# Another order for the attention steps and a fixed bank for the Q projection in a two-layer streaming encoder

## The chip, the cores and the metric

One Trainium2 chip, all 8 cores. Each core runs the same program on its own data: two prompt sequences of 2048 frames and one short sample stream. The metric is device time in microseconds of the slowest core. Engines: PE is TensorE (matmul), DVE is VectorE, ACT is ScalarE, POOL is GpSimd, SP is the queue that issues most of the DMAs.

## What is computed

Layer 0 is differential attention with four heads beside a gated MLP, out of one input projection and into one output projection; layer 1 is a convolution module. Cut to what the change touches:

```python
z = einsum('btd,de->bte', rmsnorm(x), w_in)            # 1024 -> 3584
q, k, v, g_a, u_b, v_b, g_b = split(z, 7 * 512)
# two softmax maps per head (c = 0, 1), bias and chunk-causal mask
w = softmax(q1 k1 / 8 + bias) - lam * softmax(q2 k2 / 8 + bias)
o = rmsnorm(w @ v) * 0.8
out_a = o * silu(g_a)
zv = layernorm(gelu(v_b))                              # per group of 128
out_b = gelu(u_b) * (tril(w_s) @ zv + b_s) * silu(g_b)
y = x + concat(out_a, out_b) @ w_out                   # then layer 1
```

## The kernel before

The 16 tiles of 128 frames of each sequence are taken in pairs: 16 groups of two tiles, and at the end one sample tile. For a group the program runs attention and gates of tile 0, then of tile 1 (`emit_rest`), then layer 1 for both (`l1_group`). The input projections of the next pair are laid into the end of layer 1.

Every operation is put on its engine's list in the order in which Python emits it (`S.add`), each engine runs its list strictly in that order, and semaphores are derived from the keys that an operation reads and writes. So an operation that waits holds up all that was emitted after it on its engine. PSUM banks are keys too: a matmul that writes a bank waits until the last readers of that bank are done. There are eight banks: pA and pB (projections, handed out in turn by `next_pbank`), pT (transposes), pS0, pS1 and pM (scores, in turn), pO0 and pO1 (attention output).

The steps of a tile in layer 0:

- **A1** projects K, V and Q (`proj(1)`, `proj(2)`, `proj(0)`, eight matmuls of 512 columns each, L449). K is copied out by ACT (L467) and by DVE (L468), V by ACT (L474) and DVE (L475), Q by ACT (L481). Then PE transposes Q and K (`trqk`, L486) and DVE copies the result (L489, L490). With two banks in turn, K and Q of a tile share one.
- **QK(h, c)** makes the scores of head h, map c, in blocks of four key tiles (L575, L577), and ACT takes their exponential (L580). **PV(h, c)** multiplies with V (L595). **POST(h)** divides and subtracts on DVE (L602, L603, L605, L606) and sums squares on ACT (L607). **FIN** normalises (POOL, then DVE L612, L613) and multiplies with the gate on POOL (L614).
- **G0 to G4b** are the gates and the MLP. G0, G1, G2, G3 project (L449) and leave a tanh or two copies on ACT (L418; L423, L424) and multiplications on DVE (L419) and POOL (L425, L426); G1b and G2b finish a GELU (ACT L430, DVE L431); G2c and G2d are the layer norm (DVE L513, L515, L518; POOL L514, L519, L520; then DVE L525, POOL L526, L527, DVE L528); G4 is the position mixing on PE (L545) and G4b its gate (DVE L552 four times, POOL L553).
- **O0** transposes the gated result (L620; DVE L623), multiplies with the output weights (L630) and adds to x on DVE (L633). For tile 0 it is held back (`pending`) and emitted within the steps of tile 1, followed by the start of layer 1's norm (`l1_norm_a`: ACT L389, POOL, DVE L391). For tile 1 it stands at the start of `l1_group`, behind the first transposes of layer 1 (L400, DVE L403).

The order of a tile before: G0, QK0, QK1, **G1**, PV0, QK2, **G2**, PV1, (held O0), POST0, **G1b**, QK3, PV2, **G2b**, QK4, PV3, **G2c**, POST1, QK5, **G2d**, PV4, QK6, **G3**, PV5, POST2, **G4**, QK7, PV6, **G4b**, PV7, POST3, FIN. (QKn and PVn count the eight pairs of head and map.)

At the end of layer 1, A1 of the next tile 0 stands behind the first half of the layer norm (`p2_norm(0)`: DVE L815, POOL L818, ACT L821 and L822, DVE L825, POOL L828), A1 of the next tile 1 behind the second half, and then comes `p2_tail` with the last projection (L840), whose weights (wo1c) SP fetches after it has issued the stores of K and V.

Of the kernel before, what the change touches and what calls it, by code (L numbers as in the profile page):

```python
# [146 lines left out]
def build_program(n_prompt_tiles=NTILE, do_sample=True, nseq=2):  # L147
# [101 lines left out]
    pS = [ps("pS0", [128, 512], F32), ps("pS1", [128, 512], F32)]  # L249
# [48 lines left out]
    if "bias" not in _skip:  # L298
# [12 lines left out]
        for h in range(4):  # L311
            pbank = pA if h % 2 == 0 else pB
            pk = "pA" if h % 2 == 0 else "pB"
# [58 lines left out]
    def next_pbank():  # L372
        b = state["pbank"]
        state["pbank"] = 1 - b
        return (pA, "pA") if b == 0 else (pB, "pB")
# [57 lines left out]
    def l0_parts(xslot, ti, sample, seq, par):  # L433
# [6 lines left out]
        SGA, SGB, ZU, ZVB = gates[:, 0, :], gates[:, 1, :], gates[:, 2, :], gates[:, 3, :]  # L440
        ntk = ti + 1

        def proj(j):
            pb, pk = next_pbank()

            def mm(e):
                ins = None
                for dt in range(8):
                    ins = e.matmul(pb[:, :], XT[:, dt, :], w0[:, dt, j * 512:(j + 1) * 512], start=(dt == 0), stop=(dt == 7))  # L449
                return ins  # L450
            S.add("pe", mm, r=[XTK, ("w0", j)], w=[pk])
            return pb, pk
# [12 lines left out]
        def A1():  # L465
            pb, pk = proj(1)
            S.add("act", lambda e, pb=pb: e.activation(out=T[:, 0, :], in_=pb[:, :], func=AF.Copy), r=[pk], w=[("T", 0)])  # L467
            S.add("dve", lambda e, pb=pb: e.tensor_copy(qkb[:, 512:1024], pb[:, :]), r=[pk], w=["kb"])  # L468
            if sample:
                dma("sp", kso_d.ap(), T[0:16, 0, :], r=[("T", 0)])  # L470
            else:
                dma("sp", ko_d.ap()[seq, ti * 128:(ti + 1) * 128, :], T[:, 0, :], r=[("T", 0)])
            pb, pk = proj(2)
            S.add("act", lambda e, pb=pb: e.activation(out=T[:, 1, :], in_=pb[:, :], func=AF.Copy), r=[pk], w=[("T", 1)])  # L474
            S.add("dve", lambda e, pb=pb: e.tensor_copy(VA[:, ti, :, 0:128], pb[:, :].rearrange("p (h d) -> p h d", h=4)), r=[pk], w=[("VA", ti)])  # L475
            if sample:
                dma("sp", vso_d.ap(), T[0:16, 1, :], r=[("T", 1)])
            else:
                dma("sp", vo_d.ap()[seq, ti * 128:(ti + 1) * 128, :], T[:, 1, :], r=[("T", 1)])
            pb, pk = proj(0)  # L480
            S.add("act", lambda e, pb=pb: e.activation(out=qkb[:, 0:512], in_=pb[:, :], func=AF.Copy), r=[pk], w=["qb"])  # L481

            def trqk(e):
                ins = None
                for a in range(8):
                    ins = e.transpose(pT_[:, a * 128:(a + 1) * 128], qkb[:, a * 128:(a + 1) * 128], idb[:, :])  # L486
                return ins
            S.add("pe", trqk, r=["qb", "kb", "idb"], w=["pT"])
            S.add("dve", lambda e: e.tensor_copy(QT, pT_[:, 0:512].rearrange("p (h t) -> p h t", h=4)), r=["pT"], w=[QTK])  # L489
            S.add("dve", lambda e: e.tensor_copy(KT[:, :, ti * 128:(ti + 1) * 128], pT_[:, 512:1024].rearrange("p (h t) -> p h t", h=4)), r=["pT"], w=[("KT", ti)])  # L490
# [66 lines left out]
        def QK(h, c):  # L557
            ptb = (2 * h + c) % 2
            ptk = ("PT", ptb)
            for g0 in range(0, ntk, 4):  # L560
                g1 = min(ntk, g0 + 4)
                sbk = state["sbank"]
                state["sbank"] = (sbk + 1) % 3
                psb, psk = pS3[sbk]

                def qk(e, g0=g0, g1=g1, psb=psb):
                    ins = None
                    for j in range(g0, g1):
                        near = None
                        if j == ti:  # L570
                            near = (8 if sample else 0) + h
                        elif j == ti - 1:
                            near = 4 + h
                        o = psb[:, (j - g0) * 128:(j - g0 + 1) * 128]
                        ins = e.matmul(o, KT[c * 64:(c + 1) * 64, h, j * 128:(j + 1) * 128], QT[c * 64:(c + 1) * 64, h, :], start=True, stop=(near is None))  # L575
                        if near is not None:
                            ins = e.matmul(o, idb[:, :], BT[:, near, :], start=False, stop=True)  # L577
                    return ins
                S.add("pe", qk, r=[QTK, "idb"] + [("KT", j) for j in range(g0, g1)] + [("BT", k) for k in range(12)], w=[psk])
                S.add("act", lambda e, g0=g0, g1=g1, psb=psb: e.activation(out=PT[:, ptb, g0 * 128:g1 * 128], in_=psb[:, 0:(g1 - g0) * 128], func=AF.Exp, scale=0.125), r=[psk], w=[ptk])  # L580

        def PV(h, c):
            ptb = (2 * h + c) % 2
            ptk = ("PT", ptb)
            if c == 0:
                ob = state["obank"]
                state["obank"] = 1 - ob
                hc_state[h] = ob
            ob = hc_state[h]
            po, pok = pO[ob], "pO%d" % ob  # L590

            def pv(e):
                ins = None
                for j in range(ntk):
                    ins = e.matmul(po[:, c * 130:(c + 1) * 130], PT[:, ptb, j * 128:(j + 1) * 128], VA[:, j, h, :], start=(j == 0), stop=(j == ntk - 1))  # L595
                return ins
            S.add("pe", pv, r=[ptk, "VAc", "VAc2"] + [("VA", j) for j in range(ntk)], w=[pok])
# [47 lines left out]
        return {"A": [A0, A0b, A1], "G": [G0, G1, G2, G1b, G2b, G2c, G2d, G3, G4, G4b], "H": H, "O": [O0]}

    def emit_A(parts):
        for p in parts:
# [3 lines left out]
    def emit_rest(parts, after_first_O=None):  # L652
        pending = None
        for p in parts:
            H, G = list(p["H"]), list(p["G"])
            G.pop(0)()
            for n, f in enumerate(H):
                f()
                if n == 4 and pending is not None:
                    pending()  # L660
                    pending = None
                    if after_first_O is not None:
                        after_first_O()
                        after_first_O = None
                if n % 2 == 1 and G:
                    G.pop(0)()
            while G:
                G.pop(0)()
            if pending is not None:
                pending()  # L670
            pending = p["O"][0]
        return pending
# [372 lines left out]
```

How the kernel before makes its waits and increments, by code:

```python
        def run(ename, eng):  # L124
            waited = {}
            for op in self.ops[ename]:
                for d in sorted(op.deps, key=lambda d: d.val):
                    k = id(d.sem)
                    if waited.get(k, 0) < d.val:
                        eng.wait_ge(d.sem, d.val)
                        waited[k] = d.val
                if op.fn is None:
                    continue
                ins = op.fn(eng)
                if op.dma:
                    ins.then_inc(op.sem, 16)
                elif op.needed:
                    ins.then_inc(op.sem, 1)
```

## Time and profile before

| | us |
|---|---|
| median of 2 runs | 4017.03 (4016.6 to 4017.46) |
| the profiled execution | 4029.55 |
| its span, first to last instruction of the slowest core (core 5) | 4028.0 |
| spans of the eight cores | 3977.1 to 4028.0 |
| busy: PE, DVE, ACT, POOL | 2548.4, 1143.1, 1103.9, 1047.9 |

All rows are of core 5. A row of a timeline gives the start, the duration, the engine, the line, the operation and its operands with buffer numbers left out, and in brackets the idle time of that engine just before, with what ended it. "x8" joins eight instructions in a row.

### The profile page before, as it was taken

How to read it: one execution, taken by the hardware profiler on the slowest of the kernel's cores; microseconds unless marked ns; L12 is line 12 of the kernel's file. 1: busy time of each engine (PE TensorE's matmuls, PEld its weight loads, DVE VectorE, ACT ScalarE, POOL GpSimd, SP SyncE). 2: the span in 40 equal slices, each digit the busy share in tenths (PEclk: the TensorE clock that was granted, in tenths of full speed). 3: DMA queues.
4: the chain of work that ended last, by engine and by line, in shares of the span. 5: the costliest groups of instructions: out<-in, count | busy, mean ns of one | idle time of the engine just before them, and what ended most of it. 6: DMA issues, size and time to landing. Idle time of an engine off the chain costs nothing.

```text
span 4028.0 us, 78404 instructions; the slowest of 8 cores (3977.1 to 4028.0 us)
## 1 busy us (share of the span) xinstructions
PE 2548.4 (63%) x30272; PEld 1683.0 (42%) x30272; DVE 1143.1 (28%) x2328; ACT 1103.9 (27%) x2457; POOL 1047.9 (26%) x1344
## 2 busy tenths in 40 slices
PE   0056676666676677767657676676776766777163
PEld 0025353444444454544424253545354444555142
DVE  0032423233332323232232423232323223222221
ACT  0021313232322424143212222231423233241131
POOL 1122322223222322222232322232322222222311
PEclk9988877787878787877868687878877787878566
DMA  9821112121201011110111111111211120211411
GB/s 131 136 73 49 68 49 69 48 69 39 79 24 56 38 54 64 49 69 27 55 53 54 47 58 59 54 64 49 69 49 69 33 82 3 70 38 51 70 32 61
DMA packets 109727, 232.40 MB, mean 58 GB/s; under 512 B 46525, under 2 KB 64605, under 8 KB 109361
## 3 DMA queue, kind: packets, MB, share of 16 engines
q1 hardware_dynamic: 60129, 205.37, 15.3%
q0 software_dynamic: 49232, 22.02, 4.8%
q8 instruction: 245, 4.01, 0.4%
q14 instruction: 121, 0.99, 0.1%
HBM read 206.18 MB, written 43.26 MB: 62 GB/s over the span
## 4 chain that ended last, share of the span: by engine, by line
PE 48%; ACT 13%; issue 12%; DVE 11%; DMA 8%; POOL 5%; SPq 1%; DVEq 1%; ACTq 1%; POOLq 0%
PE pB L746 7%; PE pS L746 6%; PE pA L449 5%; PE pB L449 4%; PE pA L719 4%; PE pS L719 3%; PE pO L595 3%; DMA wo1c<-wo1s_scr 3%; ACT PT L580 2%; PE pA L630 2%; PE pS L575 2%; PE pA L840 2%; ACT T L821 2%; PE pB L630 2%; PE pB L719 2%
## 5 line engine op out<-in xcount | busy, mean ns | idle before, releaser
L449 PE MATMUL pA<-w,xnT 128*128 128x512 bf16 x928 | 315.6, 501 | 100.5 <-DVE qkb L468 83.1
L724 POOL TENSOR_TENSOR dgc<-blk,wdwT 128x992 bf16<-128x992 f32 x136 | 265.6, 1962 | 398.4 <-PE pB L746 204.1
L449 PE MATMUL pB<-w,xnT 128*128 128x512 bf16 x920 | 305.9, 492 | 56.2 <-DVE qkb L468 52.1
L746 PE MATMUL pB<-uT,dgc 32*32 32x256 bf16 (+1 forms) x8432 | 277.8, 292 | 58.9 <-DVE PT L737 55.1
L595 PE MATMUL pO<-VA,PT 128*128 128x130 bf16 x2312 | 236.7, 266 | 80.9 <-ACT PT L580 80.6
L575 PE MATMUL pS<-qT,KT 64*128 64x128 bf16 x1562 | 202.5, 252 | 119.7 <-ACT PT L580 117.1
L746 PEld LDWEIGHTS pB<-uT,dgc 32*32 32x32 bf16 x8432 | 232.6, 101 | 100.3 <-issue 73.5
L746 PE MATMUL pS<-uT,dgc 32*32 32x256 bf16 (+1 forms) x8432 | 242.4, 268 | 36.5 <-DVE PT L737 32.5
L580 ACT ACTIVATE PT<-pS 128x512 bf16<-128x512 f32 (+3 forms) x454 | 241.2, 534 | 42.6 <-PE pS L575 12.5
L595 PEld LDWEIGHTS pO<-VA,PT 128*128 128x128 bf16 x2312 | 199.4, 122 | 127.4 <-issue 116.4
L746 PEld LDWEIGHTS pS<-uT,dgc 32*32 32x32 bf16 x8432 | 210.7, 92 | 64.6 <-issue 51.7
L449 PEld LDWEIGHTS pA<-w,xnT 128*128 128x128 bf16 x928 | 110.4, 124 | 258.9 <-issue 219.9
L719 PE MATMUL pS<-PT,w1c 128*128 128x256 bf16 (+1 forms) x1632 | 184.7, 270 | 39.3 <-ACT ysq L753 39.3
L378 POOL TENSOR_SCALAR stt<-stt 128x1 f32<-128x1 f32 (+1 forms) x132 | 25.4, 192 | 678.0 <-ACT xs L389 337.8
L719 PE MATMUL pA<-PT,w1c 128*128 128x256 bf16 (+1 forms) x1088 | 153.6, 304 | 70.0 <-ACT ysq L753 44.8
L575 PEld LDWEIGHTS pS<-qT,KT 64*128 64x128 bf16 x1562 | 117.6, 107 | 184.4 <-issue 162.9
L449 PEld LDWEIGHTS pB<-w,xnT 128*128 128x128 bf16 x920 | 106.7, 121 | 201.3 <-issue 155.3
L719 PEld LDWEIGHTS pS<-PT,w1c 128*128 128x128 bf16 x1632 | 153.0, 98 | 68.5 <-issue 51.9
L818 POOL TENSOR_TENSOR T<-T,PT 128x256 f32<-128x256 f32 (+1 forms) x136 | 108.7, 827 | 238.8 <-DVE T L815 238.8
L840 PE MATMUL pA<-wo1c,yb 128*128 128x256 bf16 x528 | 88.2, 338 | 110.1 <-POOL yb L828 38.8
L752 ACT ACTIVATE yb<-pB,cols 128x256 bf16<-128x256 f32 (+1 forms) x68 | 31.9, 469 | 459.3 <-PE pB L746 459.3
L719 PEld LDWEIGHTS pA<-PT,w1c 128*128 128x128 bf16 x1088 | 111.8, 109 | 108.5 <-issue 86.6
(193 smaller groups left out, 4048.4 us busy)
## 6 DMA issues: line engine op xcount, KB each, us to landing
w1c<-w1s_scr SPq DMA_DIRECT2D x136, 768.0 KB, 4.4
wo1c<-wo1s_scr SPq DMA_DIRECT2D x68, 512.0 KB, 4.4
xg<-x SPq DMA_DIRECT2D x32, 512.0 KB, 4.8
y<-T SPq DMA_DIRECT2D x32, 512.0 KB, 3.0
ko<-T SPq DMA_DIRECT2D x32, 256.0 KB, 2.1
vo<-T SPq DMA_DIRECT2D x32, 256.0 KB, 2.3
w<-w_in POOLq DMA_DIRECT2D x7, 1024.0 KB, 37.0
w1c<-w_in POOLq DMA_DIRECT2D x24, 256.0 KB, 12.7
```

The costliest lines, as they stand in the source:

```text
L449: ins = e.matmul(pb[:, :], XT[:, dt, :], w0[:, dt, j * 512:(j + 1) * 512], start=(dt == 0), stop=(dt == 7))
L575: ins = e.matmul(o, KT[c * 64:(c + 1) * 64, h, j * 128:(j + 1) * 128], QT[c * 64:(c + 1) * 64, h, :], start=True, stop=(near is None))
L580: S.add("act", lambda e, g0=g0, g1=g1, psb=psb: e.activation(out=PT[:, ptb, g0 * 128:g1 * 128], in_=psb[:, 0:(g1 - g0) * 128], func=AF.Exp ...
L595: ins = e.matmul(po[:, c * 130:(c + 1) * 130], PT[:, ptb, j * 128:(j + 1) * 128], VA[:, j, h, :], start=(j == 0), stop=(j == ntk - 1))
L630: ins = e.matmul(pb[:, :], XT[:, et, :], wo0[:, et, j * 512:(j + 1) * 512], start=(et == 0), stop=(et == 7))
L719: ins = e.matmul(dst, wv[:, dt, s_, :], XN[:, dt, 0:Tn], start=(dt == 0), stop=(dt == 7))
L724: S.add("pool", lambda e: e.tensor_tensor(dgc[:, c % 2, :, :], blk31[:, :].unsqueeze(1).to_broadcast([128, 31, 32]), wdwT[:, c, :].unsquee ...
L746: ins = e.matmul(pc[32 * b:32 * b + 32, 0:Tn], dgc[32 * b:32 * b + 32, c % 2, w_, :], uT[32 * b:32 * b + 32, c, w_:w_ + Tn], start=(w_ == ...
L752: S.add("act", lambda e: e.activation(out=yb[:, c, 0:Tn], in_=pc[:, 0:Tn], func=AF.Identity, bias=cols[:, 2, c:c + 1]), r=[pck, ("cols", 2 ...
L818: S.add("pool", lambda e, t1=t1: e.tensor_tensor(t1, t1, R_, ALU.mult), r=[k1, ("PT", 0)], w=[k1])
L821: S.add("act", lambda e, c=c, t1=t1, t2=t2: e.activation(out=t2, in_=t1, func=AF.Tanh, scale=cols[:, 3, c:c + 1], bias=cols[:, 4, c:c + 1] ...
L840: ins = e.matmul(pb[:, k * 256:(k + 1) * 256], yb[:, ct, k * 128:(k + 1) * 128], wv[:, ct, :], start=(ct == 0), stop=(ct == 7))
```

## The change

Two things. `proj` takes a bank, and the projection of Q always writes pS0 and no longer pA or pB in turn. And the steps are kept as eight triples (next QK, PV, POST), and `emit_rest` puts one gate step between the QK and the PV of every triple; the held O0 comes after the QK of the second triple, ahead of the gate step.

The order of a tile now: G0, QK0, QK1, **G1**, PV0, QK2, (held O0), **G2**, PV1, POST0, QK3, **G1b**, PV2, QK4, **G2b**, PV3, POST1, QK5, **G2c**, PV4, QK6, **G2d**, PV5, POST2, QK7, **G3**, PV6, **G4**, PV7, POST3, FIN, **G4b**.

```diff
-        def proj(j):
-            pb, pk = next_pbank()
+        def proj(j, bank=None):
+            pb, pk = next_pbank() if bank is None else bank
...
-            pb, pk = proj(0)
+            pb, pk = proj(0, bank=(pS[0], "pS0"))
...
-        H = []
-        H.append(lambda: QK(0, 0))
+        Hs = {"first": (lambda: QK(0, 0)), "steps": [], "fin": FIN}
         for n, (h, c) in enumerate(hcs):
-            if n + 1 < 8:
-                H.append(lambda n=n: QK(*hcs[n + 1]))
-            H.append(lambda h=h, c=c: PV(h, c))
-            if c == 1:
-                H.append(lambda h=h: POST(h))
-        H.append(FIN)
+            pre = (lambda n=n: QK(*hcs[n + 1])) if n + 1 < 8 else None
+            post = (lambda h=h: POST(h)) if c == 1 else None
+            Hs["steps"].append((pre, (lambda h=h, c=c: PV(h, c)), post))
...
             G.pop(0)()
-            for n, f in enumerate(H):
-                f()
-                if n == 4 and pending is not None:
+            Hs["first"]()
+            for n, (pre, pv, post) in enumerate(Hs["steps"]):
+                if pre is not None:
+                    pre()
+                if n == 1 and pending is not None:
                     pending()
                     pending = None
                     if after_first_O is not None:
                         after_first_O()
                         after_first_O = None
-                if n % 2 == 1 and G:
+                if G:
                     G.pop(0)()
+                pv()
+                if post is not None:
+                    post()
+            Hs["fin"]()
             while G:
                 G.pop(0)()
```

PE in tile 1 of the first pair (two key tiles), from QK2 on. L449 is G2, L595 is PV1, L620 and L630 are the held O0 of tile 0. Before:

```order
L575 MATMUL pS<-qT,KT 128x128
L577 MATMUL pS<-BT,idb 128x128
L449 MATMUL pB<-w,xnT 128x512 x8
L595 MATMUL pO<-VA,PT 128x130 x2
L620 MATMUL pT<-idb,xs 128x128 x8
L630 MATMUL pA<-wo,xnT 128x512 x8
L630 MATMUL pB<-wo,xnT 128x512 x8
```

Now:

```order
L575 MATMUL pS<-qT,KT 128x128
L577 MATMUL pS<-BT,idb 128x128
L620 MATMUL pT<-idb,xs 128x128 x8
L630 MATMUL pB<-wo,xnT 128x512 x8
L630 MATMUL pA<-wo,xnT 128x512 x8
L449 MATMUL pB<-w,xnT 128x512 x8
L595 MATMUL pO<-VA,PT 128x130 x2
```

The held O0 moved ahead of G2 and PV1.

DVE in the same tile, around POST1 (L602 to L606) and the layer norm of G2c (L513 to L518) and G2d (L525, L528). Before:

```order
L431 SCALAR_TENSOR_TENSOR T<-T 128x512
L513 TENSOR_REDUCE stt<-T 128x4
L515 TENSOR_REDUCE stt<-T 128x4
L518 SCALAR_TENSOR_TENSOR stt<-stt 128x4
L602 RECIPROCAL stt<-pO 128x2
L603 TENSOR_TENSOR stt<-stt 128x1
L605 TENSOR_SCALAR T<-pO,stt 128x128
L606 SCALAR_TENSOR_TENSOR T<-pO,stt,T 128x128
L525 TENSOR_SCALAR T<-T,stt 128x128 x4
L528 CAST gates<-T 128x512
```

Now:

```order
L431 SCALAR_TENSOR_TENSOR T<-T 128x512
L602 RECIPROCAL stt<-pO 128x2
L603 TENSOR_TENSOR stt<-stt 128x1
L605 TENSOR_SCALAR T<-pO,stt 128x128
L606 SCALAR_TENSOR_TENSOR T<-pO,stt,T 128x128
L513 TENSOR_REDUCE stt<-T 128x4
L515 TENSOR_REDUCE stt<-T 128x4
L518 SCALAR_TENSOR_TENSOR stt<-stt 128x4
L525 TENSOR_SCALAR T<-T,stt 128x128 x4
L528 CAST gates<-T 128x512
```

POST1 stands ahead of the layer norm's sums, directly behind the second GELU's L431.

DVE at the end of the same tile and the start of layer 1 (L612 and L613 are FIN, L552 is G4b, L403 is layer 1's first norm, L623 is O0). Before:

```order
L552 SCALAR_TENSOR_TENSOR T<-pB,bsT,gates 128x128 x4
L602 RECIPROCAL stt<-pO 128x2
L603 TENSOR_TENSOR stt<-stt 128x1
L605 TENSOR_SCALAR T<-pO,stt 128x128
L606 SCALAR_TENSOR_TENSOR T<-pO,stt,T 128x128
L612 TENSOR_TENSOR T<-T,stt 128x512
L613 TENSOR_TENSOR T<-T,subgb 128x512
L403 TENSOR_TENSOR PT<-pT,cols 128x8x128
```

Now:

```order
L419 SCALAR_TENSOR_TENSOR gates<-T,pA 128x512
L602 RECIPROCAL stt<-pO 128x2
L603 TENSOR_TENSOR stt<-stt 128x1
L605 TENSOR_SCALAR T<-pO,stt 128x128
L606 SCALAR_TENSOR_TENSOR T<-pO,stt,T 128x128
L612 TENSOR_TENSOR T<-T,stt 128x512
L613 TENSOR_TENSOR T<-T,subgb 128x512
L552 SCALAR_TENSOR_TENSOR T<-pB,bsT,gates 128x128 x4
L403 TENSOR_TENSOR PT<-pT,cols 128x8x128
```

G4b's four operations stood ahead of POST3 and now stand behind FIN; the gate L419 of G3 now stands directly ahead of POST3.

## Rows read from the trace of the kernel before

**Rows 1.** The page, its first line.
```profile
span 4028.0 us, 78404 instructions; the slowest of 8 cores (3977.1 to 4028.0 us)
```

**Rows 2.** Line L468 (DVE's copy of K): who waited for it, us in total, times.
```profile
  PE pA L449: 83.1, 15
  PE pB L449: 52.1, 15
```

**Rows 3.** Timeline of all engines, end of layer 1 of group 10 (counted from 0).
```profile
2613.61 0.59 ACT L474 ACTIVATE T<-pB 128x512 f32<-128x512 f32 x1
...
2613.81 0.69 DVE L468 CAST qkb<-pA 128x512 bf16<-128x512 f32 x1
...
2614.64 3.57 PE L449 MATMUL pA<-w,xnT 128*128 128x512 bf16 x8 [5.58 <-DVE qkb L468]
...
2618.31 0.60 ACT L481 ACTIVATE qkb<-pA 128x512 bf16<-128x512 f32 x1 [4.12 <-PE pA L449]
...
2619.05 1.01 PE L486 MATMUL pT<-idb,qkb 128*128 128x128 bf16 x8 [0.84 <-ACT qkb L481]
...
2629.27 12.71 SPq L256 DMA_DIRECT2D wo1c<-wo1s_scr  x4
...
2631.35 0.61 PE L486 MATMUL pT<-idb,qkb 128*128 128x128 bf16 x8 [0.84 <-ACT qkb L481]
...
2635.20 3.57 PE L840 MATMUL pA<-wo1c,yb 128*128 128x256 bf16 x16 [3.24 <-issue]
```

**Rows 4.** Timeline of PE, tile 1 of the next group (8 key tiles), us 2687 to 2703.
```profile
2687.76 1.89 PE L449 MATMUL pB<-w,xnT 128*128 128x512 bf16 x8
2689.49 0.62 PE L595 MATMUL pO<-VA,PT 128*128 128x130 bf16 x8
...
2693.22 1.89 PE L630 MATMUL pB<-wo,xnT 128*128 128x512 bf16 x8
...
2702.53 0.48 PE L575 MATMUL pS<-qT,KT 64*128 64x128 bf16 x3 [5.67 <-ACT PT L580]
```

**Rows 5.** Timeline of ACT, the same stretch.
```profile
2696.07 1.06 ACT L389 ACTIVATE yb<-xg 128x1024 bf16<-128x1024 f32 x1 [5.23 <-DVE xg L633]
...
2700.98 0.31 ACT L607 ACTIVATE junk<-T 128x128 bf16<-128x128 f32 x1 [3.76 <-DVE T L606]
...
2701.29 0.61 ACT L430 ACTIVATE T<-T 128x512 f32<-128x512 f32 x1
```

**Rows 6.** Timeline of DVE, second half of the same tile and start of layer 1.
```profile
2703.70 0.69 DVE L431 SCALAR_TENSOR_TENSOR T<-T 128x512 f32<-128x512 f32 x1 [1.00 <-ACT T L430]
...
2706.47 0.16 DVE L518 SCALAR_TENSOR_TENSOR stt<-stt 128x4 f32<-128x4 f32 x1
...
2708.29 1.71 DVE L525 TENSOR_SCALAR T<-T,stt 128x128 f32<-128x128 f32 x4 [0.35 <-POOL stt L520]
2712.92 0.43 DVE L528 CAST gates<-T 128x512 bf16<-128x512 f32 x1 [2.92 <-POOL T L527]
...
2715.80 1.71 DVE L552 SCALAR_TENSOR_TENSOR T<-pB,bsT,gates 128x128 f32<-128x128 f32 x4
...
2723.43 1.22 DVE L403 TENSOR_TENSOR PT<-pT,cols 128x1024 bf16<-128x1024 bf16 x1
```

**Rows 7.** Timeline of PE, end of the same tile and start of layer 1.
```profile
2717.70 0.61 PE L595 MATMUL pO<-VA,PT 128*128 128x130 bf16 x8 [2.40 <-ACT PT L580]
...
2725.06 1.01 PE L620 MATMUL pT<-idb,xs 128*128 128x128 bf16 x8 [6.30 <-POOL uT L695]
```

**Rows 8.** Timeline of all engines, tile 0 of group 8 (one key tile), us 2026 to 2043.
```profile
2028.54 1.04 POOL L514 TENSOR_TENSOR T<-T 128x512 f32<-128x512 f32 x1 [1.67 <-DVE T L431]
...
2040.96 1.15 POOL L553 TENSOR_TENSOR xs<-T,gates 128x512 bf16<-128x512 f32 x1 [4.16 <-DVE stt L602]
2041.00 1.13 DVE L603 TENSOR_TENSOR stt<-stt 128x1 f32<-128x1 f32 x1
```

**Rows 9.** Line L603, all instructions: duration ns least, median, most.
```profile
L603 DVE TENSOR_TENSOR stt<-stt x132: 158/160/1132, 253.2 to 3894.5; 128x1 f32<-128x1 f32 x132
```

More of the change, by code:

```diff
@@ L635, in l0_parts @@
         hcs = [(h, c) for h in range(4) for c in range(2)]
-        H = []
-        H.append(lambda: QK(0, 0))
+        Hs = {"first": (lambda: QK(0, 0)), "steps": [], "fin": FIN}
         for n, (h, c) in enumerate(hcs):
-            if n + 1 < 8:
-                H.append(lambda n=n: QK(*hcs[n + 1]))
-            H.append(lambda h=h, c=c: PV(h, c))
-            if c == 1:
-                H.append(lambda h=h: POST(h))
-        H.append(FIN)
-        return {"A": [A0, A0b, A1], "G": [G0, G1, G2, G1b, G2b, G2c, G2d, G3, G4, G4b], "H": H, "O": [O0]}
+            pre = (lambda n=n: QK(*hcs[n + 1])) if n + 1 < 8 else None
+            post = (lambda h=h: POST(h)) if c == 1 else None
+            Hs["steps"].append((pre, (lambda h=h, c=c: PV(h, c)), post))
+        return {"A": [A0, A0b, A1], "G": [G0, G1, G2, G1b, G2b, G2c, G2d, G3, G4, G4b], "H": Hs, "O": [O0]}
     def emit_A(parts):
@@ L654, in emit_rest @@
         for p in parts:
-            H, G = list(p["H"]), list(p["G"])
+            Hs, G = p["H"], list(p["G"])
             G.pop(0)()
-            for n, f in enumerate(H):
-                f()
-                if n == 4 and pending is not None:
+            Hs["first"]()
[3 more added lines that the diff above has]
+                if n == 1 and pending is not None:
                     pending()
```

## Prediction

> **What bounds the kernel now.** I first read the span [rows 1]: core 5 needs 4028.0 us, and the profiled execution as a whole took 4029.55, 1.55 more for what lies around the span. No engine is busy for two thirds of it. So the time is in waits between engines that each run their list in order, and the question is not what becomes cheaper but which wait ends last.
>
> Next I read who waits for DVE's copy of K [rows 2]. PE waits for it 15 times before a matmul into pA, 5.54 us each, and 15 times before one into pB, 3.47 us each. Fifteen is the number of groups that have a successor: one wait per tile whose projections are laid into layer 1's end. The timeline of one such end [rows 3] shows the pattern, and the reader should follow it by the clock. K's copy on DVE ends at 2613.81 + 0.69 = 2614.50. Only then does PE start Q's eight matmuls (2614.64, after 5.58 us of idleness), because K and Q share the bank. They take 3.57 us; ACT copies Q at 2618.31; PE transposes at 2619.05. Behind the transposes stands the second half of the layer norm, and with it everything up to the fetch of wo1c at 2629.27 and the last projection at 2635.20.
>
> Then I read a tile 1 in its first half [rows 4, 5]. After the held O0 (its last matmuls at 2693.22, 1.89 us) PE has a few score blocks to do and then stands still for 5.67 us until 2702.53, waiting for an exponential. ACT's list says why: the square for layer 1's norm (L389) waits 5.23 us for O0's sum, POST0's L607 waits another 3.76, and the exponentials stand behind both. Last I read the end of the tile [rows 6, 7]: PV7 waits 2.40 us for an exponential, and O0 of tile 1 starts at 2725.06 after 6.30 us of idleness, in which DVE and POOL finish the normalisation.
>
> **Part A, the bank.** With pS0, Q's matmuls no longer wait for K's copy; they run in the idle time before it. The wait does not vanish: the transposes need K's copy as well, so the stall moves from the projection to the transposes. They can start when both copies are there. K's copy ends at 2614.50. Q's copy on ACT follows V's, which starts at 2613.61; it would end near 2614.8. Adding the 0.14 that lies between K's copy and the matmul in [rows 3], the transposes start at about 2614.85 instead of 2619.05: 4.2 us earlier, about Q's 3.57 us and ACT's 0.60. All that stands behind on DVE, POOL, ACT and SP shifts with it.
>
> Tile 1 of the same pair would by itself gain something again (its transposes are at 2631.35). I count that as nothing, because the last projection waits for wo1c, which SP fetches behind the stores of K and V, and those shift by 4.2 us only: 2635.20 becomes 2631.0. If the fetch were not the last wait, up to 2.6 us more per group would show (1.89 us for eight matmuls at their quicker pace [rows 4] and about 0.7 for the copy). The sum takes 15 groups times 4.2, so 63 us saved; the bounds are 54 (3.6 us, Q's matmuls alone) and 102 (6.8 us).
>
> **Part B, the early O0.** In tile 1, O0 and the norm's square are emitted ahead of G2 and PV1. O0 then ends earlier by what these take: from 2687.76 to the end of PV1 at 2690.11, 2.35 us [rows 4]. On ACT the exponentials of QK3 also pass G1b's tanh, 0.61 us [rows 5], of which I count 0.55, since neighbours overlap a little. G2 and PV1 now run while DVE, ACT and POOL work on the norm, so the stall of 5.67 us becomes about 2.8. I take 2.9 us for each of 16 pairs: 46 us. The lower bound is 1.2 us (PV1 and the tanh, if O0 must wait for the previous tile's late gate, part C); the upper 4.8, if G2's eight matmuls go at 3.57 us as Q's did [rows 3] plus PV1 and the tanh.
>
> **Part C, the late G4b.** At the tile's end DVE now has four operations of G4b between FIN and layer 1's L403: 1.71 us [rows 6]. They ran before PV7's end until now, hidden. POOL's product L553 (1.15 us, [rows 8]) follows them. L403 starts at 2723.43; with the four ahead of it, they end at 2725.14, L553 at about 2726.4, and O0 starts near 2726.7 instead of 2725.06 [rows 7]. That is 1.65 us for the last tile of each group and for the sample tile, 17 times: 28 us lost. In tile 0 of a pair O0 is held back long enough to hide it, except in the shortest tiles; bounds 1.2 (only the product late) to 2.9 us (1.71 and 1.15 both in full), 20 to 49 us.
>
> **Part D, POST and the layer norm change places.** POST1 now stands ahead of G2c. That lets QK5's exponentials start earlier by up to the 2.2 us from L431's end (2704.39) to L518's end (2706.63) [rows 6]. But G2c now comes after POST1 and one score step later, and G2d's L528, which waits for two POOL products, now stands ahead of POST2. Before, L528 came 8.5 us after L431's end (at 2712.92). Now POST1 (1.3 us, from L518's end to L525 less the 0.35 wait) comes first, then the sums (2.2), then POOL's small steps, which POST1 used to cover (1.3 and 0.35, so 1.7), and the 4.6 from L525 to L528: 9.8, so L528 and POST2 behind it are up to 1.3 us late, and L431 itself stands behind one step's exponentials more. I estimate 0.6 to 1.9 us where the tile is short; where it has 11 or more key tiles, PE's own work covers that, and G3's projection now fills part of the wait ahead of PV7. G3's gate on DVE ahead of POST3 costs short tiles another 0.6. I take 0.3 us lost per tile over 33 tiles, 10 us; bounds 0.7 us gained to 1.9 lost, 23 gained to 63 lost.
>
> **Part E, a collision.** L603, a DVE operation with both inputs in SBUF, takes 0.16 us at the median and 1.13 at most [rows 9]; the long one starts 0.04 us after POOL's L553 and ends with it [rows 8]. In the new order L603 of POST1 comes right behind L431, and L431 is what starts POOL's L514 of 1.04 us [rows 8]. So where PV3 is done by then, L603 lasts until L514 ends: about 0.65 us more than the 0.4 that L602 and L603 need. I count it in two of three tiles on the path: 33 times 0.65 times two thirds, 14 us lost; bounds 0 and 32 us (0.97 each time).
>
> The Trainium skill, "SBUF — State Buffer", section "Who interferes with whom", says that a DVE instruction with two SBUF inputs contends with a GpSimd instruction that reads SBUF, whoever comes second waiting for the whole instruction. [Rows 8] agree, 1.13 us beside 1.15. By that rule alone part E would be at its upper end, 32 us, and the total 18 us worse.
>
> **The sum.** Saved 63 and 46, lost 28, 10 and 14: 57 us. From 4029.55 that gives 3972.5, a factor of 0.9859; on the median of 4017.03, **3960 us**, 1.4% faster.
>
> **Rivals.** *Faster by over 2%.* G3 between QK7 and PV6 covers the wait before PV7 (2.40 us in [rows 7]) in most tiles, and D turns into a gain: A 63, B 46, C 28 lost, D 23 gained, 1.0 us of the wait ahead of PV7 regained in 33 tiles, E 14 lost: 123 us, 3894. For it speaks that the projection is the only large piece of PE work that can be moved, against it that PV7 waits on a chain through L528, which came later. It passes 2% once D and E together cost nothing. 20 in 100 for about that, and my forecast's own upper end adds 8.
>
> *The attention steps give everything back, only the bank stays.* B is eaten by C, D at half its upper bound (32) and E: 63 + 46 - 28 - 32 - 14 = 35 us, 3982. For it speaks that short tiles are bound by the DVE and POOL chain and not by PE. 24 in 100.
>
> *Slower.* L528 ahead of POST2 is the one place where a chain that was beside the path now blocks it. Since G3 no longer stands ahead of PV5, a short tile can reach POST2 when L525 has only begun, and then waits until L528's end, 5.1 us (2708.29 to 2713.35 in [rows 6]). If nothing covered that, every tile would lose it: 33 times 5.1 is 168 us; with 63 and 46 saved and 28 and 14 lost, 101 us slower, 4118. From 2.0 us per tile on the change gains nothing. Against it: QK7, G3 (1.89 to 3.57 us) and PV6 stand there for PE to do. 5 in 100 for over 2% slower.
>
> *The bank does nothing*, because the transposes wait for a later copy or the fetch of wo1c does not move: 46 - 28 - 10 - 14, no change, 4023. SP's fetch stands behind the store of V, which waits for ACT's L474, and that shifts; so 3 in 100.
>
> My forecast holds the other 48 in 100, of which 8 lie beyond 2%; its own range is 3930 to 3985. A difference of 2% is about what a measurement of this kernel can tell from no change. That makes 28 in 100 for faster, 67 for within 2%, 5 for slower. The range of 3905 to 4000 leaves out the strongest gain and the losses.
>
> **What would show it right or wrong.** L468's two rows among PE's waits before L449 must be gone, and a wait of about 4 us before L486 must stand there; wo1c's fetch must follow the first L486 as before but the group's end come 4.2 us sooner. The wait before QK3 or QK4 in tile 1 must shrink from 5.67 to about 2.8 us. The idle time before L620 at a tile 1's end must grow to about 8 us. L603's mean must rise and many of its instances end with L514. The forecast is wrong if PE's wait before PV7 or L545 grows by more than 2 us per tile (then L528 decides), or if A's gain is found again as idle time before L840.

## The result: 0.6% slower, and the profile after

| | before | after |
|---|---|---|
| median, us | 4017.7 (10 runs, 4007.5 to 4034.7) | 4043.9 (11 runs, 4035.7 to 4047.5) |
| ratio to before, 95% interval | 1 | 1.0060 [1.0046, 1.0075] |

The forecast was 3960 us, and the result lies outside its range. By the 2% bound it is no change; the interval says slower. The page of the changed kernel, beside [rows 1]:

```profile
span 4044.2 us, 78472 instructions; the slowest of 8 cores (4018.9 to 4044.2 us)
...
PE 2572.7 (64%) x30272; PEld 1704.7 (42%) x30272; DVE 1167.3 (29%) x2328; ACT 1098.2 (27%) x2457; POOL 1052.8 (26%) x1344
```

The same number of instructions on each engine as before, but PE and DVE are each 24 us longer busy. PE's waits (time in total, times, longest):

```profile
PE pT L620 <- POOL uT L697: 111.9, 14, 8.5
...
PE pO L595 <- ACT PT L580: 90.7, 45, 4.6
...
PE pT L486 <- ACT qkb L481: 89.6, 33, 4.5
...
PE pA L842 <- DMA wo1c<-wo1s_scr: 68.6, 24, 6.5
...
PE pA L449 <- DVE T L552: 13.8, 14, 1.9
```

The two L468 rows of [rows 2] are gone and the wait stands before L486, as forecast. (Behind line 636 the changed kernel's lines are two higher: L842 was L840.) The last row is new: a projection waits for the gate G4b. The end of layer 1 in group 10, PE's timeline, beside [rows 3]:

```profile
2621.96 1.01 PE L486 MATMUL pT<-idb,qkb 128*128 128x128 bf16 x8 [4.21 <-ACT qkb L481]
2622.77 3.62 PE L449 MATMUL pA<-w,xnT 128*128 128x512 bf16 x8
...
2631.85 0.61 PE L486 MATMUL pT<-idb,qkb 128*128 128x128 bf16 x8 [1.47 <-ACT qkb L481]
2636.92 3.36 PE L842 MATMUL pA<-wo1c,yb 128*128 128x256 bf16 x15 [4.46 <-issue]
```

The stall of 4.21 us stands where forecast. From the second transposes to the projection it is 5.07 us, 3.85 before: the second tile's own gain is waited away there.

Now the end of a tile, tile 0 of group 11, all engines in order of time. L595 at 2671.86 is PV5, L449 is G3, L602 to L607 are POST2, L595 at 2681.49 is PV7:

```profile
2671.86 0.97 PE L595 MATMUL pO<-VA,PT 128*128 128x130 bf16 x7
...
2673.45 1.71 DVE L525 TENSOR_SCALAR T<-T,stt 128x128 f32<-128x128 f32 x4 [1.66 <-POOL stt L520]
2674.03 3.62 PE L449 MATMUL pB<-w,xnT 128*128 128x512 bf16 x8
...
2678.08 0.43 DVE L528 CAST gates<-T 128x512 bf16<-128x512 f32 x1 [2.92 <-POOL T L527]
2678.43 0.16 DVE L602 RECIPROCAL stt<-pO 128x2 f32<-128x2 f32 x1
...
2679.87 0.31 ACT L607 ACTIVATE junk<-T 128x128 bf16<-128x128 f32 x1 [7.11 <-DVE T L606]
2680.09 0.19 ACT L607 ACTIVATION_READ_ACCUMULATOR junk<-T 128x1 f32 x1
2680.18 0.58 ACT L580 ACTIVATE PT<-pM 128x512 bf16<-128x512 f32 x1
...
2681.49 0.56 PE L595 MATMUL pO<-VA,PT 128*128 128x130 bf16 x7 [2.45 <-ACT PT L580]
```

PV5 ended at 2672.83, and POST2's first operation ran 5.6 us later, because G2d's L525 and L528 stand ahead of it on DVE and wait for POOL. QK7's exponential on ACT stands behind POST2's square, and PV7 behind the exponential. The same tile in the kernel before, PV5, L528, POST2's first operation and PV7:

```profile
2673.95 0.43 DVE L528 CAST gates<-T 128x512 bf16<-128x512 f32 x1 [2.92 <-POOL T L527]
2674.33 0.87 PE L595 MATMUL pO<-VA,PT 128*128 128x130 bf16 x7
...
2675.94 0.16 DVE L602 RECIPROCAL stt<-pO 128x2 f32<-128x2 f32 x1
...
2679.00 0.92 PE L595 MATMUL pO<-VA,PT 128*128 128x130 bf16 x7 [2.26 <-ACT PT L580]
```

There L528 stands ahead of POST2 as well, but G3's projection stands ahead of PV5, so POST2 runs only 0.7 us behind PV5. PV7 waits 2.26 us all the same: in the changed kernel G3's 3.62 us fill a part of the way from PV5 to PV7, but POST2 comes 4.9 us later. Over the 33 tiles POST2 starts 1.54 us behind PV5 on average before and 4.17 after; PE's wait ahead of PV7 is 45.5 us in all before and 42.9 after. ACT's wait for L606, before and after:

```profile
ACT junk L607 <- DVE T L606: 372.1, 131, 6.0
```

```profile
ACT junk L607 <- DVE T L606: 451.9, 132, 8.9
```

80 us more, in a row that the prediction had not named among its signs. L603, beside [rows 8, 9], in the same tile, DVE and POOL:

```profile
2668.15 1.04 POOL L514 TENSOR_TENSOR T<-T 128x512 f32<-128x512 f32 x1 [3.09 <-DVE stt L602]
2668.19 1.01 DVE L603 TENSOR_TENSOR stt<-stt 128x1 f32<-128x1 f32 x1
```

It starts 0.04 us behind POOL's product and ends with it. Counted in the timelines, 50 of 132 last over 0.4 us (11 before), and all 132 together 62.5 us (29.7). Of the 50, 33 stand in POST1, one in every tile, and end with L514; the other 17 stand in POST0 and end with POOL's L426.

Two kernels were compared stage by stage: the time between marks on the instruction starts, mean over the 15 groups with a predecessor, as difference to the kernel before. "Projections" runs from layer 1's statistics to the first transposes (L486), "layer 1's end" to the first matmul with wo1c, "tile 0" and "tile 1" each to its FIN (L612), "last O0" to O0 behind tile 1. "Whole group" runs from one layer 1's statistics to the next and so holds the rest of layer 1 too.

| us per group | projections | layer 1's end | tile 0 | tile 1 | last O0 | whole group |
|---|---|---|---|---|---|---|
| after | -3.99 | -0.36 | +1.71 | +2.60 | +1.62 | +1.58 |

The bank's 4 us are there, the 1.62 of part C too. What was not forecast is 4.3 us more in the two tiles, where a gain was expected. (Below, a median takes in the runs in which one die was granted a lower clock, a ratio leaves them out, microseconds saved or lost are differences of ratios times 4017 us, and the trace of one run, the cut G4b, is read on core 3, since cores 4 to 7 were granted a clock of 0.77 there and the others 0.79.)

### The profile page after: what moved, and what is told of

Read it like the earlier page. It is cut to its first block, busy times and chain, and to the rows that moved or that the text cites. A ratio compares the mean times of both kernels' runs of the same rounds, so it can differ in the third digit from the quotient of the medians.

```text
span 4044.2 us, 78472 instructions; the slowest of 8 cores (4018.9 to 4044.2 us)
## 1 busy us (share of the span) xinstructions
PE 2572.7 (64%) x30272; PEld 1704.7 (42%) x30272; DVE 1167.3 (29%) x2328; ACT 1098.2 (27%) x2457; POOL 1052.8 (26%) x1344
## 4 chain that ended last, share of the span: by engine, by line
PE 41%; issue 14%; DVE 13%; ACT 13%; DMA 8%; POOL 7%; SPq 1%; DVEq 1%; ACTq 1%; POOLq 0%
PE pB L748 7%; PE pS L748 6%; PE pA L721 4%; PE pS L721 3%; DMA wo1c<-wo1s_scr 3%; PE pA L449 3%; PE pB L449 2%; ACT PT L580 2%; PE pA L842 2%; PE pA L630 2%; ACT T L823 2%; PE pO L595 2%; PE pB L630 2%; POOL stt L379 2%; PE pB L721 2%
## 5 line engine op out<-in xcount | busy, mean ns | idle before, releaser
L449 PE MATMUL pA<-w,xnT 128*128 128x512 bf16 x792 | 293.3, 537 | 35.1 <-DVE gates L419 16.8
L595 PE MATMUL pO<-VA,PT 128*128 128x130 bf16 x2312 | 243.7, 271 | 90.8 <-ACT PT L580 90.7
L575 PE MATMUL pS<-qT,KT 64*128 64x128 bf16 x1562 | 211.3, 261 | 116.2 <-ACT PT L580 113.6
L449 PE MATMUL pB<-w,xnT 128*128 128x512 bf16 x792 | 260.1, 488 | 7.6 <-DVE stt L602 7.3
L595 PEld LDWEIGHTS pO<-VA,PT 128*128 128x128 bf16 x2312 | 205.6, 125 | 137.7 <-issue 127.4
L842 PE MATMUL pA<-wo1c,yb 128*128 128x256 bf16 x528 | 98.3, 364 | 126.4 <-DMA wo1c<-wo1s_scr 68.6
L449 PEld LDWEIGHTS pA<-w,xnT 128*128 128x128 bf16 x792 | 97.9, 129 | 171.9 <-issue 148.2
L607 ACT ACTIVATE junk<-T 128x128 bf16<-128x128 f32 x132 | 41.0, 310 | 451.9 <-DVE T L606 451.9
L575 PE MATMUL pM<-qT,KT 64*128 64x128 bf16 x750 | 113.2, 261 | 74.0 <-ACT PT L580 73.1
L732 DVE SCALAR_TENSOR_TENSOR uT<-T,pS 128x256 bf16<-128x256 f32 (+1 forms) x68 | 28.1, 414 | 450.5 <-ACT T L731 444.1
```

Source lines behind the costliest of these rows:

```text
L607: S.add("act", lambda e: e.activation(out=junk[:, 0:128], in_=oh_, func=AF.Square, accum_out=stt[:, 36 + h:37 + h]), r=[("T", 5)], w=[("os ...
L842: ins = e.matmul(pb[:, k * 256:(k + 1) * 256], yb[:, ct, k * 128:(k + 1) * 128], wv[:, ct, :], start=(ct == 0), stop=(ct == 7))
```

## The experiments

Every run against the kernel before, on the same chip. "O0" is the mean time from tile 0's FIN to the held O0's first transpose. The stages are worked out as above.

| kernel | median, us | ratio, 95% interval | tile 0 | tile 1 | last O0 | group | O0 |
|---|---|---|---|---|---|---|---|
| before | | 1 | | | | | 8.38 |
| after | 4043.9 | 1.0060 [1.0046, 1.0075] | +1.71 | +2.60 | +1.62 | +1.58 | 8.72 |
| bank only | 3960.4 | 0.9876 [0.9822, 0.9930] | -0.19 | -0.24 | 0 | -4.57 | 8.17 |
| order only | 4110.0 | 1.0239 [1.0173, 1.0305] | +0.62 | +2.40 | +1.63 | +4.54 | 8.49 |
| POST2 first | 4005.1 | 0.9978 [0.9953, 1.0003] | -0.78 | +1.28 | +1.62 | -1.61 | 8.92 |
| one input | 4014.1 | 0.9969 [0.9934, 1.0005] | +1.33 | +0.58 | +1.63 | -1.14 | 8.40 |
| both | 3970.6 | 0.9876 [0.9845, 0.9907] | -0.86 | -0.26 | +1.62 | -3.64 | 8.66 |
| cut G4b | 4004.1 | 0.9956 [0.9924, 0.9989] | +1.04 | -0.04 | +1.11 | -1.49 | 6.43 |
| all three | 3911.4 | 0.9699 [0.9640, 0.9758] | -0.83 | -2.76 | +1.11 | -6.83 | 6.16 |
| G4b ahead of POST3 | 4071.5 | 1.0107 [1.0035, 1.0180] | +3.75 | +1.98 | 0 | +1.35 | 6.03 |
| sums early | 3992.6 | 0.9891 [0.9827, 0.9954] | +1.41 | -0.01 | 0 | -2.85 | 6.00 |
| early O0 only | 3993.7 | 0.9937 [0.9912, 0.9962] | +0.43 | -1.70 | 0 | -1.58 | 5.65 |
| early O0, one input | 3980.8 | 0.9909 [0.9877, 0.9942] | +0.73 | -2.09 | 0 | -0.89 | 5.93 |

### The two halves of the change

The bank only, on the kernel before:

```diff
...
-            pb, pk = proj(0)
+            pb, pk = proj(0, bank=(pS[0], "pS0"))
```

> The kernel before with the pinned bank of Q's projection as its only edit. My theory after reading the changed kernel's trace is that this part is worth what was forecast: the first transposes (L486) stand 4.0 us sooner in each of the 15 groups with a successor, and the fetch of wo1c takes the second tile's own gain of 2.4 us back, so 15 x 4.1 = 61 us saved: about 3957 us, ratio 0.985. Rival: the 4 us only turn up because the new order of the attention steps gives them room, and alone they come back as idle time ahead of layer 1's first exponentials: 4000 to 4018 us. Wait to look at: K's L468 ahead of L449 gone among PE's waits, a wait for Q's copy ahead of L486 in its place.

The order only: the same edit undone in the kernel after.

> The changed kernel with Q's projection back in the rotating banks, so that the new order of the attention steps acts alone. My theory: the order costs what the bank gives and a little more, so the time is that of the changed kernel plus about 61 us: 4100 to 4110 us, ratio 1.02 against the kernel before. Rival: the order is neutral, as forecast (46 saved, 52 lost), and the two parts hinder one another: 4010 to 4050 us.

Measured 3960.4 and 4110.0. The two theories held: the halves act separately (0.9876 times 1.0239 is 1.011, after 1.006, within the intervals). The bank is worth its forecast within its interval, and the order, forecast at a loss of 6 us, costs some 2%. PE's timeline of the bank only, end of layer 1 in group 10:

```profile
2564.10 1.01 PE L486 MATMUL pT<-idb,qkb 128*128 128x128 bf16 x8 [4.20 <-ACT qkb L481]
...
2573.99 0.61 PE L486 MATMUL pT<-idb,qkb 128*128 128x128 bf16 x8 [1.45 <-ACT qkb L481]
2578.49 3.57 PE L840 MATMUL pA<-wo1c,yb 128*128 128x256 bf16 x16 [3.90 <-issue]
```

### L528 ahead of POST2, and the collision

```diff
-                if G:
+                if G and n != 5:
                     G.pop(0)()
                 pv()
                 if post is not None:
                     post()
+                if n == 5:
+                    G.pop(0)()
```

> The changed kernel with G2d's step (L528 among its operations on DVE) behind PV5 and POST2 instead of ahead of them. Theory that L528 blocks POST2: L602 of POST2 no longer follows L528 by 0.35 us but starts when PV5 ends; ACT's wait for L607 falls from 451.9 us towards the 372.1 of the kernel before, the exponentials of QK7 and PV7 come up to 2 us sooner in each of 33 tiles: 3980 to 4020 us, 24 to 64 below the changed kernel. Rival: what is late is the chain to L528 itself (sums one score step later), which G3 and L552 and the held O0 wait for in any case, so POST2 first only moves the wait to PV7's neighbours or to the end of the tile: 4035 to 4050 us.

4005.1 us: 33 us below the changed kernel (1.0060 - 0.9978, times 4017). The theory held, near its small end. Tile 0 of group 11 in this run, beside the fence above:

```profile
2633.71 0.96 PE L595 MATMUL pO<-VA,PT 128*128 128x130 bf16 x7
...
2634.78 0.17 DVE L602 RECIPROCAL stt<-pO 128x2 f32<-128x2 f32 x1 [1.35 <-PE pO L595]
...
2636.53 0.58 ACT L580 ACTIVATE PT<-pM 128x512 bf16<-128x512 f32 x1
...
2640.67 0.43 DVE L528 CAST gates<-T 128x512 bf16<-128x512 f32 x1 [2.92 <-POOL T L527]
...
2641.24 0.38 PE L545 MATMUL pA<-gates,wmT 128*128 128x128 bf16 x4 [0.99 <-DVE gates L528]
2641.46 0.56 PE L595 MATMUL pO<-VA,PT 128*128 128x130 bf16 x7
```

POST2 starts 0.1 us behind PV5, PV7 (last row) waits for nothing, and in exchange G4's matmuls wait 0.99 us for L528. ACT's wait for L606 fell to 364.0 us, PE's ahead of the PVs from 90.7 to 47.9: its 42.9 us ahead of PV7 are gone. Since the kernel before had 45.5 us there, with G3 ahead of PV5, a part of the 33 us may be won over its order too; POST2 ahead of G2d was not tried on the kernel before.

L603 with one input in SBUF, on the changed kernel:

```diff
-e.tensor_tensor(stt[:, 33:34], stt[:, 33:34], NLAM, ALU.mult)
+e.tensor_scalar(stt[:, 33:34], stt[:, 33:34], NLAM, None, ALU.mult)
```

> The changed kernel with L603 taking its factor as a scalar operand instead of as a second input tile; the arithmetic is the same. In the changed kernel 50 of the 132 L603 last over 0.4 us and all of them together 62.5 us, against 11 and 29.7 before. Theory E: the long ones are DVE waiting for a product on POOL; with one input they fall to the 0.16 us of the others, 62.5 - 21 = 41 us less on DVE, most of it ahead of an exponential that PE waits for: 20 to 40 us below the changed kernel, 4005 to 4025 us. Rival: only tile 1's POST0 and POST1 stand on the path, or the one-input form waits for POOL just the same: 4035 to 4050 us.

4014.1 us, 37 us below the changed kernel. The theory held. L603 of this run:

```profile
L603 DVE TENSOR_SCALAR stt<-stt x132: 212/214/217, 249.5 to 3876.1; 128x1 f32<-128x1 f32 x132
```

None of the 132 is long any more. The Trainium skill, "SBUF — State Buffer", section "Who interferes with whom", says that a DVE instruction with at most one SBUF input, outside the modes that take both ports, does not contend with GpSimd: the row agrees, 217 ns at most where the two-input form reached 1016.

Both mends together:

> The changed kernel with both mends: G2d behind POST2, and L603 with a scalar operand. Against the kernel before, a group of the changed kernel lasts 1.58 us longer; the first mend alone took 3.19 us off it, the second alone 2.72. Theory that the two are separate losses: they add up, 5.9 us off each of 15 groups, 88 us below the changed kernel: 3950 to 3970 us, about the time of the bank alone, so that the early O0 just pays for the late G4b. Rival: both shorten the one wait ahead of POST2's squares, and together they give little more than one of them: 3990 to 4010 us.

3970.6 us, ratio 0.9876, as the bank only: the theory held, the losses are separate. The traces agree. From the start of PV3 to the start of PV7, a stretch with the same matmuls in every kernel, a tile lasts 15.62 us before (mean of 33) and 1.67 us longer in the changed kernel; with POST2 first 0.58 of this is left, with one input 0.92, and with both the stretch is 0.27 us shorter than before. But this left no gain for the early O0.

### The early O0 and the late G4b

The early O0 only, on the kernel before, and then with the one-input L603 (in its expectation the bracket on 4 of 7 instructions is a slip and means nothing):

```diff
-                if n == 4 and pending is not None:
+                if n == 3 and pending is not None:
```

> The kernel before with the held O0 emitted one place sooner, ahead of G2 and PV1, and nothing else moved: part B alone, with G4b, the sums and POST1 in their old places. As forecast it saves 2.9 us for each of 16 pairs, 46 us: about 3971 us, ratio 0.9885. Rival: O0 waits for the normalised output of the tile before it, or the exponentials behind its sum are late all the same, and only what QK3's exponentials pass (G1b's tanh, 0.6 us) is won: 4000 to 4015 us. A third: G2 behind the norm's square delays the gate's whole chain, and the short tiles lose at their end what they win here: 4018 to 4040 us.

> The early O0 alone (4 of the 7 instructions in its tile's wait as forecast, G4b in its old place), with L603 taking a scalar operand. The early O0 alone made 1.58 us a group where 2.9 had been forecast, and the long L603 went from 11 to 30 (29.7 to 43.3 us). Theory: what is missing are the collisions, so 0.9 us or more a group comes back: 2.5 to 2.9 us by 15, 3975 to 3980 us, ratio 0.990. Rival: the early O0's gain is capped at 1.6 by what G2 loses behind it, and the one-input form only wins what it would win in the kernel before (its 11 long ones, under 10 us): 3985 to 3995 us.

3993.7 and 3980.8 us, 25 and 37 us saved. O0 comes 2.73 us sooner (8.38 to 5.65), close to the 2.9 of part B. The rivals that saw no gain fell. That collisions ate the rest is not shown: the two intervals overlap, and in the traces the group is not shorter with one input (-0.89 against -1.58). In the changed kernel O0 came no sooner at all, 8.72. Why, shows group 9 of the changed kernel, DVE and PE at the seam of its two tiles:

```profile
2259.30 0.69 DVE L612 TENSOR_TENSOR T<-T,stt 128x512 f32<-128x512 f32 x1 [2.26 <-POOL stt L379]
...
2260.71 1.71 DVE L552 SCALAR_TENSOR_TENSOR T<-pA,bsT,gates 128x128 f32<-128x128 f32 x4
...
2262.57 3.33 PE L449 MATMUL pA<-w,xnT 128*128 128x512 bf16 x8 [1.89 <-DVE T L552]
```

G4b reads the bank of the position mixing, and behind FIN it reads it late. The next tile's G1 gets the same bank in turn and waits, 14 times in the run (the last row of PE's waits). In all 16 pairs it starts 3.26 to 3.62 us behind FIN; the held O0 stands behind G1 on PE. In the first row DVE is idle for 2.26 us, room for G4b's 1.71. So G4b was cut in two, its DVE half ahead of FIN:

```diff
+        def G4c():
             S.add("pool", lambda e: e.tensor_tensor(xs[:, 512:1024], T[:, 3, :], SGB, ALU.mult), ...)
...
+            G.pop(0)()
             Hs["fin"]()
```

> The changed kernel with G4b cut in two: its four DVE operations (L552) stand between POST3 and FIN, where DVE is idle for 2.25 us before L612, and only POOL's product stays behind FIN. Theory: the bank of the position mixing is read out 3.3 us sooner, the next tile's G1 no longer waits for L552, and the held O0 starts 1 to 2.7 us sooner after tile 0's FIN; after tile 1's FIN, O0 comes 0.85 us sooner, since only the product of 1.15 us is left of the 1.62 lost and L403 follows at once: 1.9 to 3.5 us by 15 groups, 28 to 53 us, 3991 to 4016 us. Rival: O0 was late because the next tile's projection and scores stand ahead of it on PE at the lower clock, not because of the bank: only the 0.85 us come back, 4025 to 4035 us.

4004.1 us, 42 us below the changed kernel: theory. O0 comes at 6.43, tile 1 is 2.64 us shorter, and the last O0 0.51 us sooner (0.85 expected). The rival is not wholly out. G1 starts 2.23 us behind FIN on average of the 15 groups where it was 3.28, and its eight matmuls take 2.55 us where they took 3.34: of the 2.29 us that O0 gains, 1.05 are the bank's and 0.79 those of quicker matmuls in G1. With all three mends:

> The changed kernel with all three mends: POST2 ahead of G2d, L603 with a scalar operand, G4b cut in two. The first two alone gave 3970.6 us, the time of the bank alone. Theory: the third gives the early O0 back, 1.9 to 3.5 us a group: 3918 to 3942 us, ratio 0.975 to 0.981. Rival: with the other two mended another wait (L528 ahead of G4's matmuls, which PE now waits for) sets the tile's end, and the third wins only its 0.85 us: 3955 to 3965 us.

3911.4 us, the theory and a little better than it. The same seam there, group 9 (L614 is L612 of before):

```profile
2182.03 1.71 DVE L552 SCALAR_TENSOR_TENSOR T<-pA,bsT,gates 128x128 f32<-128x128 f32 x4
2184.34 0.69 DVE L614 TENSOR_TENSOR T<-T,stt 128x512 f32<-128x512 f32 x1 [0.61 <-POOL stt L379]
...
2184.97 1.89 PE L449 MATMUL pA<-w,xnT 128*128 128x512 bf16 x8
```

G1 waits for nothing. Against the bank only (0.9876) the mended order now wins 1.8%.

Two mends that failed, on the kernel after: G4b whole ahead of POST3, and G2b and G2c in one gate step.

```diff
                 pv()
+                if n == 7:
+                    G.pop(0)()
```

```diff
-G1b, G2b, G2c, G2d,
+G1b, lambda: (G2b(), G2c()), G2d,
```

> The changed kernel with G4b emitted behind PV7 and ahead of POST3 and FIN, so that its four DVE operations no longer stand between FIN and the last tile's held O0. Theory of the forecast's part C (1.65 us for 17 tiles, found as 1.62 us in the trace): 27 us saved, about 4017 us. Rival: ahead of POST3 the same 1.7 us delay the reciprocal of the last head and so FIN, and nothing is won: 4035 to 4050 us.

> The changed kernel with G2b and G2c in one gate step, so that the sums stand ahead of POST1 again, G2d one step sooner than POST2, and G4b ahead of PV7: parts C and D (and most of E) undone, the bank and the early O0 kept. If C and D are what ate the gain and the early O0 is worth something by itself: below the bank alone (3960 us), 3915 to 3950. Rival: the early O0 is worth nothing in this kernel, since what stands behind it waits for DVE, ACT and POOL and not for PE: 3955 to 3975 us. If D and C are not the cause: 4020 or more.

The first took the 1.62 us off the last O0 and lost them elsewhere: tile 0 grows by 2.04 us against the changed kernel, ACT's wait for L606 to 528.9 us, and 84 L603 are long (95.2 us). Its rival held: nothing is won, and the two intervals overlap, so that nothing more is shown lost either. The second has a ratio of 0.9891, about that of the bank only, as its rival had it: tile 1's loss is gone, most of tile 0's is not, and 33 L603 are still long. What tile 0 loses there was not followed further.

### The fetch, and the best version

The first two fetches of wo1c, taken out of `p2_tail`, ahead of tile 1's A1: with the bank, without it, with the bank, the early O0 and one input, and on all three mends.

```diff
...
         p2["norm"][1]()
+        p2["fetch"]()
         if nxt:
             nxt[3]()
         p2["tail"]()
```

> The kernel before with the pinned bank, and the first two pieces of wo1c fetched ahead of the second tile's projections instead of behind its stores of K and V. With the bank alone the second tile's transposes come 2.57 us sooner and the last projection gives 2.28 us of it back, PE waiting for wo1c 70.6 us in all. Theory: the fetch decides there, so 15 x 2.3 = 34 us less than the bank alone: 3925 us, ratio 0.977. Rival: behind the fetch another wait ends at the same time (the norm of the layer's end, or the next projection's pieces): 3950 to 3960 us.

> The kernel before with the early fetch of wo1c alone, the bank not pinned. Bank and fetch together took 10.25 us off a group where the bank alone took 4.57. Theory: PE's idle 3.2 us ahead of the first matmul with wo1c in the kernel before is the fetch alone, so 15 x 3.2 = 49 us: 3968 us, ratio 0.988, and bank and fetch are separate gains of which the second tile's 2.5 us need both. Rival: without the bank the fetch only lets the next thing in line (Q's copy, the transposes) wait: 4005 to 4018 us.

> The kernel before with what won by itself: the pinned bank, the early fetch of wo1c, the early O0 alone, and L603 with a scalar operand. Bank and fetch took 10.25 us off a group and the early O0 1.58; the 30 long L603 that came with the early O0 cost 43.3 - 21 = 22 us of DVE time, half of it taken as on the path, 0.8 us a group. Theory that the gains add up: 12.6 us by 15 groups, 189 us: about 3830 us, ratio 0.953. Rival: the early O0 wins nothing more once the layer's end is shorter: 3855 to 3870 us.

> The three mends and the early fetch of wo1c. The fetch took 5.7 us a group off the bank alone, 85 us. Theory: it is a gain of another stage and adds up: 3833 to 3857 us, ratio 0.953 to 0.960, as good as the best so far (3851) or better. Rival: the early fetch pays less behind the new order, 3870 us or more.

| kernel | median, us | ratio, 95% interval |
|---|---|---|
| bank and fetch | 3870.3 | 0.9599 [0.9540, 0.9659] |
| fetch only | 3975.0 | 0.9881 [0.9846, 0.9916] |
| bank, fetch, early O0, one input | 3851.2 | 0.9580 [0.9546, 0.9613] |
| three mends and fetch | 3845.0 | 0.9504 [0.9447, 0.9561] |

The bank with the fetch beat its theory of 3925 us. I had counted only the 2.3 us that the fetch took back, not the 3.24 us that PE already waited there before [rows 3]; the fetch only shows them (48 us expected 49). PE in group 10 with bank and fetch:

```profile
2521.41 0.61 PE L486 MATMUL pT<-idb,qkb 128*128 128x128 bf16 x8 [1.44 <-ACT qkb L481]
2522.38 1.91 PE L845 MATMUL pA<-wo1c,yb 128*128 128x256 bf16 x16 [0.37 <-issue]
```

The wait of 3.90 us is 0.37. The early O0 and the one input on top won 0.2%, within the intervals, so that run decides nothing. The stages of bank, fetch and both add up to 10.25 us a group, of the bank and the fetch alone to 4.57 and 3.39: the other 2.3, the second tile's own gain, need both. The three mends with the fetch are the best version, 5.0% faster than before and 5.5% faster than the change as made (0.9504 over 1.0060).

## Why the prediction was wrong, point by point

The forecast of 57 us saved missed the result by 81 us. Differences of ratios times 4017 us; each is uncertain by 12 to 22 us, so that their sum agrees with the result in part by luck. The cut G4b also leaves 1.11 of C's 1.62 us at the last O0, and POST2 first and one input together bring the way from PV3 to PV7 0.27 us below that of the kernel before, so C is somewhat more than its row says and D and E together somewhat less.

| term | forecast | measured | by |
|---|---|---|---|
| A, bank | -63 | -50 (by the stages 15 times 4.57, -69) | bank only |
| B, early O0 | -46 | -25 by itself, -37 with one input (in the sum) | early O0; early O0, one input |
| C, late G4b | +28 | +42 | cut G4b |
| D, POST and layer norm | +10 | +33 | POST2 first |
| E, L603 | +14 | +37 | one input |
| sum | -57 | +25 (result +24) | |

- **A was right**, and its mechanism: first transposes 3.99 us sooner (4.2 forecast; 2614.8 and 0.14 make 2614.94, so its own rows give 4.1), tile 1's own gain taken by the wait for wo1c.
- **B's mechanism was right by itself** (O0 2.73 us sooner, 2.9 forecast), though 25 us came of it and not 46; in the changed kernel O0 came no sooner. The step that failed is in part C: "In tile 0 of a pair O0 is held back long enough to hide it". That was read from a kernel in which O0 was late. With O0 early, the late G4b holds back G1 by its PSUM bank, and O0 behind it. B and C were priced each against the old order, and they meet at one seam. B's lower bound had named the late gate, for O0 itself and not for G1's bank.
- **C after the last tile was right**: 1.62 us, forecast 1.65.
- **D was mis-sized**: 0.3 us a tile taken, 33 us by 33 tiles is 1.0, inside the bounds (up to 1.9). The slower rival had the mechanism: L602 waited the 5 us behind L528 that it named. What it held against itself is so as well: PE's QK7 and G3 cover most of it, 2.45 us being left ahead of PV7. The prediction says that L528 "now stands ahead of POST2"; it did before too, and what changed is that G3 no longer stands between them.
- **E was mis-sized**: two thirds of 0.65 us in 33 tiles taken, 14; measured 37, near the upper bound of 32, which was also what the Trainium skill's rule gave ("SBUF — State Buffer", "Who interferes with whom"). L603 met POOL in POST1 of every tile, not of two in three, for 1.01 us on average, and in POST0 as well (0.95 us at 2703.68 in group 11).
- The signs named: L468's rows, the wait ahead of L486 and the idle time before L620 (111.9 us by 14 is 8.0) came as forecast. So did L603's mean (62.5 by 132 is 0.47 us, 0.22 before), with its median still at 160 ns. The wait before QK4 in the tile of [rows 4] shrank from 5.67 to 3.63 us, 2.8 forecast. The falsifier for D, PE's wait before PV7 or L545 grown by over 2 us a tile, did not fire (45.5 to 42.9 us and 34.0 to 29.0 us in all); the loss stood in ACT's wait for L606 and in a longer way from PV3 to PV7.

## What to carry to other kernels

Price an order change on the new order: before calling a moved step hidden, list what its operands hold (here a PSUM bank) and who is next in turn for it, with the other moves already made. On an engine that runs its list in order, an operation that waits for another engine belongs behind work that is ready and on the path; read the waits of the engine between, not only those of PE. Where PE idles ahead of a fetched weight, look first at what the DMA's issue is queued behind.

## What was not expected

A DVE instruction on 128 x 1 elements cost 1.0 us for standing beside a POOL product, 50 times; a scalar operand in place of the second input cured it for 0.05 us more each (214 ns against 160).

The granted clock. Tile 1 of group 11, from FIN to FIN, PE by windows: start and end, length, PE busy, granted clock, DMA share, GB/s, and below it the sum over the 15 groups. Before:

```profile
2683.60:2722.00 38.40, 24.52 (x195) 0.79 0.01 1
...
sum 651.80, PE 436.90; mean PE 29.13
```

After:

```profile
2686.20:2729.00 42.80, 30.05 (x205) 0.70 0.01 1
...
sum 690.90, PE 482.30; mean PE 32.15
```

The 15 windows after hold 66 more matmuls (3316 against 3250), as PE runs less far ahead of FIN. Over the same 3412 matmuls, from the end of PV7 in tile 0 to the end of PV7 in tile 1, PE was busy for 487.0 us of 652.7 before and for 523.6 of 691.0 after: its idle time stayed (166 and 167 us), its matmuls took longer. Eight matmuls of a projection take 3.62 us at the low level (granted 0.50, 1.2 GHz) and 1.89 at the high one (granted 1.00, 2.4 GHz), both in one group; G1, which now stands behind the wait for its bank, took 2.65 us or more in every pair. With all three mends the same matmuls took 496.0 us of 611.2. Over the whole run the granted clock was 0.80 before and 0.79 on both dies after. So tile 1's loss stands in the profile as slower matmuls; that the waits in new places are why the clock was lower was not shown, as no run changed one without the other.
